# A chunked linear-attention mixer recast: sixteen heads at once in four 64-step blocks of 64x64 quadrant products

**Profile.** How to read it: one execution, slowest core, us unless ns; L and a number is a source line. 1 busy time by engine, 2 the same in 40 slices (tenths; PEclk the granted TensorE clock), 3 DMA queues, 4 the chain that set the end, 5 groups by cost and what they waited for, 6 DMA issues and landing times.

```text
span 4398.1 us, 59227 instructions
## 1 busy us (share of the span) xinstructions
PE 3987.0 (91%) x24546; PEld 3350.7 (76%) x24546; DVE 2699.5 (61%) x3887; ACT 1824.6 (41%) x2894; POOL 1539.8 (35%) x725
## 2 busy tenths in 40 slices
...
DMA packets 53469, 711.41 MB, mean 162 GB/s; under 512 B 5968, under 2 KB 8144, under 8 KB 10832
## 3 DMA queue, kind: packets, MB, share of 16 engines
...
## 4 chain that ended last, share of the span: by engine, by line
PE 74%; DVE 17%; ACT 5%; DMA 2%; issue 2%; POOL 1%; another core or an unknown queue 0%; SPq 0%; DVEq 0%; ACTq 0%; POOLq 0%
PE ps L360 41%; PE ps L361 20%; DMA ring<-in_ada 2%; DVE pieces L313 2%; PE ps L780 2%; ACT pieces L297 2%; PE ps L2387 1%; DVE r L1163 1%; DVE opa L561 1%; PE ps L2411 1%; PE ps L2404 1%; DVE scr L3287 1%; DVE scr L3283 1%; PE ps L634 0%; PE ps L2392 0%
## 5 line engine op out<-in xcount | busy, mean ns | idle before, releaser
L360 PE MATMUL ps<-opa,pieces 128*128 128x512 f32 x6192 | 2244.4, 406 | 70.3 <-DVE pieces L313 44.9
L331 POOL TENSOR_TENSOR pieces<-ring,pieces 128x1024 fp32r<-128x1024 f32 x539 | 1357.1, 2518 | 2471.1 <-ACT pieces L297 2461.4
L361 PE MATMUL ps<-opa,pieces 128*128 128x256 f32 x6192 | 1736.6, 280 | 0.0
L297 ACT ACTIVATE pieces<-ring 128x1024 fp32r<-128x1024 f32 (+1 forms) x1110 | 1098.6, 1036 | 858.4 <-PE ps L361 851.5
L360 PEld LDWEIGHTS ps<-opa,pieces 128*128 128x128 f32 x6192 | 1170.3, 189 | 363.5 <-issue 57.3
L361 PEld LDWEIGHTS ps<-opa,pieces 128*128 128x128 f32 x6192 | 1175.7, 190 | 9.0 <-issue 5.3
L360 PE MATMUL ps<-opb,pieces 128*128 128x512 f32 x2560 | 909.0, 396 | 17.1 <-DVE pieces L313 11.5
L313 DVE TENSOR_TENSOR pieces<-ring,pieces 128x1024 fp32r<-128x1024 f32 (+1 forms) x571 | 703.8, 1233 | 273.9 <-ACT pieces L297 271.2
L361 PE MATMUL ps<-opb,pieces 128*128 128x256 f32 x2560 | 725.6, 283 | 0.0
L360 PEld LDWEIGHTS ps<-opb,pieces 128*128 128x128 f32 x2560 | 483.0, 189 | 138.0 <-issue 15.1
L361 PEld LDWEIGHTS ps<-opb,pieces 128*128 128x128 f32 x2560 | 483.5, 189 | 0.1
...
## 6 DMA issues: line engine op xcount, KB each, us to landing
...
```

Source lines behind the costliest of these rows:

```text
L297: a.do.activation(K.parts_of(p)[0][:, s, :], w[:, s, :], ACT.Copy).then_inc(*K.hi.up((p, h)))
L331: g.do.tensor_tensor(lo[:, s, :], w[:, s, :], hi[:, s, :].bitcast(F), ALU.subtract).then_inc(*K.lo2.up(p))
L360: pe.do.matmul(b[:, 0:512], hi[:, k, :], op[:, 512 * k:512 * k + 512], start=i == 0, stop=False)
L361: t = pe.do.matmul(b[:, 0:256], lo[:, k, :], half(op, 0, k), start=False, stop=i == kt - 1)
```

**Old kernel.**

- median of 3 runs: 4395.52 us (4391.94 to 4397.96)
- span of the profiled execution: 4398.1 us
- TensorE busy (products / weight loads): 3987.0 us (91%) / 3350.7 us (76%)
- VectorE, ScalarE, GpSimd busy: 2699.5, 1824.6, 1539.8 us
- share of the chain that ended last: TensorE 74%, VectorE 17%, ScalarE 5%

**Computes.**

```python
def rwkv7_mixer(h, mu, w0, w2, a0, a2, g2, k_k, k_a, r_k, ln_w, ln_b):
    ...
    log_w = -jax.nn.softplus(-(w0 + jnp.tanh(wl) @ w2).astype(f32)) - 0.5
    decay = jnp.exp(-jnp.exp(log_w))
    a = jax.nn.sigmoid((a0 + al @ a2).astype(f32))
    g = (jax.nn.sigmoid(gl) @ g2).astype(f32)
    ...
    kk = k * k_k.astype(f32).reshape(B_HEADS, B_HEAD)
    kk = kk * lax.rsqrt(jnp.maximum(jnp.sum(kk * kk, axis=-1, keepdims=True), 1e-24))
    k = k * (1.0 + (a - 1.0) * k_a.astype(f32).reshape(B_HEADS, B_HEAD))
    def step(state, inp):
        r_t, w_t, k_t, v_t, kk_t, a_t = inp
        sa = jnp.einsum('bhvk,bhk->bhv', state, -kk_t)
        state = (state * w_t[:, :, None, :] + sa[..., None] * (kk_t * a_t)[:, :, None, :]
                 + v_t[..., None] * k_t[:, :, None, :])
        return state, jnp.einsum('bhvk,bhk->bhv', state, r_t)
    ...
    _, out = lax.scan(step, state0, (tm(r), tm(decay), tm(k), tm(v), tm(kk), tm(a)))
    # then a norm over each head's channels, ln_w, ln_b, the bonus term, times g
```

**Patch.** All sixteen heads go together through four blocks of 64 steps. An operand tile is 128 partitions x 8 x 64: two heads stand one above the other on the partitions, eight pairs side by side. `pe_by_head` makes one product for each head, 64x64 by 64x64, on the partitions 0 to 63 and 64 to 127 in turn, into one bank. The elementwise products with the decay, the norms and the low-rank maps are done for all heads (`*_columns`) and then for each block (`*_prepare`). In the loop, block n+1's inverse, block n's state and output, block n-1's norm and the preparation of block n+2 are stepped in rotation. The inverse takes three doubling levels on 16x16 parts and two joining steps, as before; the product that was a transpose of T is now a product with an identity. Each phase has banks of its own (4, 2, 1 and 1 of the eight). The norm takes its mean and square sum by reductions on VectorE over 64 values, and its scaling by eight short instructions on ScalarE, in place of products with a block of ones. The two ring slots lent to this stage are both given back at the last block's `oc`.

```diff
--- before.py
+++ after.py
...
+def chunk_of(x, n):
+    return x[:, :, 64 * n:64 * n + 64]
+def each(a):
+    return a[:, None, :].broadcast_to([P, 8, 64])
+def along(a):
+    return a[:, :, None].broadcast_to([P, 8, 64])
...
 def pool_rwkv(K):
...
+    g.do.dma_start(K.rc, K.D["rwkc"][:, 0:1920]).then_inc(*K.load["rwkc"].up("rwkc", 16))
+    g.wait_ge(*K.prod.of(("slab", "uq")))
+    g.do.dma_start(K.cmask, K.D["rwkc"][:, 1920:2432]).then_inc(*K.load["rwkc2"].up("rwkc2", 16))
+def pe_by_head(K, b, w, x, start=True, stop=True):
+    for i in range(8):
+        for par in range(2):
+            r = slice(64 * par, 64 * par + 64)
+            t = K.pe.do.matmul(b[r, 64 * i:64 * i + 64], w[r, i, :], x[r, i, :] if len(x.shape) == 3 else x[r, :],
+                               start=start, stop=stop)
+    return t
+def pe_by_head_sum(K, b, *terms):
+    for i in range(8):
+        for k, (w, x) in enumerate(terms):
+            for par in range(2):
+                r = slice(64 * par, 64 * par + 64)
+                t = K.pe.do.matmul(b[r, 64 * i:64 * i + 64], w[r, i, :], x[r, i, :], start=k == 0, stop=k == len(terms) - 1)
+    return t
+def bank8(K, key):
+    return r3(K.bank[key][:, 0:512], 8)
...
+def pe_columns(K):
...
+        t = pe.do.matmul(b[0:32, 0:256], K.ind[:, i, :], K.kksq[:, i, :], start=i == 0, stop=i == 7)
...
+def pe_turned(K, n):
...
+    pe_by_head(K, b, chunk_of(K.VV, n), K.i64).then_inc(*K.prod.up(("pVT", n)))
...
+    pe.do.matmul(b[:, 0:512], K.b64, flat(K.rkb[n % 2]), start=True, stop=True).then_inc(*K.prod.up(("prk", n)))
...
+    pe_by_head(K, b, K.aaA[n], K.i64).then_inc(*K.prod.up(("pBT", n)))
...
+    pe_by_head(K, b, K.kkA[n], K.i64).then_inc(*K.prod.up(("pKT", n)))
...
+def pe_inverse(K, n):
+    pe, a = K.pe, n % 3
+    T = K.T[n % 2]
+    pe.wait_ge(*K.dve.of(("Kt", n)))
+    b = pe_bank(K, K.bi, ("BA", n), (K.dve, ("Pd", n, 0)))
+    pe_by_head(K, b, K.aaA[n], K.A[a]).then_inc(*K.prod.up(("BA", n)))
+    b = pe_bank(K, K.bi, ("Q", n), (K.dve, ("X1", n)))
+    pe_by_head(K, b, K.A[a], K.aaA[n]).then_inc(*K.prod.up(("Q", n)))
+    b = pe_bank(K, K.bi, ("BR", n), (K.dve, ("BR", n)))
+    pe_by_head(K, b, K.aaA[n], K.RW[a]).then_inc(*K.prod.up(("BR", n)))
+    yield
+    pe.wait_ge(*K.dve.of(("Qd", n, 0)))
+    b = pe_bank(K, K.bi, ("P2", n), (K.act, ("Pd", n, 1)))
+    pe_by_head(K, b, K.Qd, K.Pd).then_inc(*K.prod.up(("P2", n)))
+    b = pe_bank(K, K.bi, ("Q2", n), (K.act, ("Qd", n, 1)))
+    pe_by_head(K, b, K.Pd, K.Qd).then_inc(*K.prod.up(("Q2", n)))
+    for name, x in (("KA", K.A), ("KR", K.RW)):
+        b = pe_bank(K, K.bi, (name, n), (K.dve, (name, n)))
+        pe_by_head(K, b, K.kkA[n], x[a]).then_inc(*K.prod.up((name, n)))
+    yield
+    pe.wait_ge(*K.act.of(("Qd", n, 1)))
+    pe.wait_ge(*K.dve.of(("T", n, 0)))
+    b = pe_bank(K, K.bi, ("P2T", n), (K.dve, ("T", n, 1)))
+    pe_by_head(K, b, K.Qd, T).then_inc(*K.prod.up(("P2T", n)))
+    b = pe_bank(K, K.bi, ("Q4", n), (K.act, ("Qd", n, 2)))
+    pe_by_head(K, b, K.Pd, K.Qd).then_inc(*K.prod.up(("Q4", n)))
+    b = pe_bank(K, K.bi, ("P4", n), (K.act, ("Pd", n, 2)))
+    pe_by_head(K, b, K.Qd, K.Pd).then_inc(*K.prod.up(("P4", n)))
+    yield
+    pe.wait_ge(*K.act.of(("Qd", n, 2)))
+    pe.wait_ge(*K.act.of(("Pd", n, 2)))
+    b = pe_bank(K, K.bi, ("Q8", n), (K.act, ("Qd", n, 3)))
+    pe_by_head(K, b, K.Pd, K.Qd).then_inc(*K.prod.up(("Q8", n)))
+    pe.wait_ge(*K.dve.of(("T", n, 1)))
+    b = pe_bank(K, K.bi, ("P4T", n), (K.dve, ("T", n, 2)))
+    pe_by_head(K, b, K.Qd, T).then_inc(*K.prod.up(("P4T", n)))
+    yield
+    pe.wait_ge(*K.act.of(("Qd", n, 3)))
+    pe.wait_ge(*K.dve.of(("T", n, 2)))
+    b = pe_bank(K, K.bi, ("P8T", n), (K.dve, ("T", n, 3)))
+    pe_by_head(K, b, K.Qd, T).then_inc(*K.prod.up(("P8T", n)))
+    yield
+    for j, X in enumerate((K.X0, K.X1)):
+        pe.wait_ge(*K.dve.of(("T", n, 3 + j)))
+        b = pe_bank(K, K.bi, ("pTt", n, j), (K.act, ("Tt", n, j)))
+        pe_by_head(K, b, T, K.i64).then_inc(*K.prod.up(("pTt", n, j)))
+        b = pe_bank(K, K.bi, ("pPx", n, j), (K.act, ("Px", n, j)))
+        pe_by_head(K, b, X, T).then_inc(*K.prod.up(("pPx", n, j)))
+        yield
+        pe.wait_ge(*K.act.of(("Px", n, j)))
+        b = pe_bank(K, K.bi, ("Tn", n, j), (K.dve, ("T", n, 4 + j)))
+        pe_by_head(K, b, K.Tt, K.Px).then_inc(*K.prod.up(("Tn", n, j)))
+        yield
+def act_inverse(K, n):
+    a = K.a
+    yield
+    a.wait_ge(*K.prod.of(("Q2", n)))
+    a.wait_ge(*K.dve.of(("T", n, 0)))
+    a.do.activation(K.Pd, bank8(K, ("P2", n)), ACT.Copy).then_inc(*K.act.up(("Pd", n, 1)))
...
+def dve_inverse(K, n):
+    v, T = K.v, K.T[n % 2]
+    v.wait_ge(*K.prod.of(("BA", n)))
+    v.do.tensor_tensor(K.Pd, bank8(K, ("BA", n)), each(K.u16), ALU.mult).then_inc(*K.dve.up(("Pd", n, 0)))
+    v.wait_ge(*K.prod.of(("Q", n)))
+    v.do.tensor_tensor(K.Qd, bank8(K, ("Q", n)), each(K.l16), ALU.mult).then_inc(*K.dve.up(("Qd", n, 0)))
+    v.wait_ge(*K.dve.of(("Pd", n, 0)))
...
+def pe_chunk(K, n):
+    pe, S, a, d = K.pe, K.S[(n - 1) % 2], n % 3, n % 2
+    b = pe_bank(K, K.bc, ("pRb", n), (K.act, ("Rb", n)))
+    pe.wait_ge(*K.act.of(("KT", n)))
+    pe.wait_ge(*K.dve.of(("T", n, 5)))
+    if n:
+        pe.wait_ge(*K.dve.of(("S", n - 1)))
+    pe_by_head_sum(K, b, *([(K.A[a], S)] if n else []), (K.KA[d], K.VTc[d])).then_inc(*K.prod.up(("pRb", n)))
+    yield
+    yield
+    b = pe_bank(K, K.bc, ("pUb", n), (K.act, ("Ub", n)))
+    pe.wait_ge(*K.act.of(("Rb", n)))
+    pe_by_head(K, b, K.T[d], K.Rb).then_inc(*K.prod.up(("pUb", n)))
+    yield
+    yield
+    pe.wait_ge(*K.act.of(("Ub", n)))
+    if n < 3:
+        b = pe_bank(K, K.bc, ("pS", n), (K.dve, ("Ss", n)))
+        pe_by_head_sum(K, b, (K.BTc[d], K.Ub), (K.KTc[d], K.VTc[d])).then_inc(*K.prod.up(("pS", n)))
+    yield
+    yield
+    b = pe_bank(K, K.bo, ("po", n), (K.dve, ("oc", n)))
+    pe_by_head_sum(K, b, *([(K.RW[a], S)] if n else []), (K.BR[d], K.Ub),
+                   (K.KR[d], K.VTc[d])).then_inc(*K.prod.up(("po", n)))
+    yield
+def dve_chunk(K, n):
...
+        v.do.tensor_tensor(K.Ss, bank8(K, ("pS", n)), K.S[(n - 1) % 2], ALU.add).then_inc(*K.dve.up(("Ss", n)))
...
+    v.do.tensor_tensor(K.S[n % 2], K.Ss, along(K.we[n % 3]), ALU.mult).then_inc(*K.dve.up(("S", n)))
...
+def pe_finish(K, n):
...
+    for _ in range(5):
+        yield
...
+    pe_by_head(K, b, K.oc, K.i64).then_inc(*K.prod.up(("py", n)))
+    yield
+def act_finish(K, n):
...
+    a.do.activation(K.osq, K.oc, ACT.Square).then_inc(*K.act.up(("osq", n)))
...
+    a.do.activation(K.ovar, K.ovar, ACT.Sqrt, bias=K.eps[64e-5], scale=1.0 / 64).then_inc(*K.act.up(("oroot", n)))
...
+    for i in range(8):
+        a.do.activation(K.oc[:, i, :], K.oc[:, i, :], ACT.Copy, scale=K.ovar[:, i:i + 1]).then_inc(*K.act.up(("on", n)))
...
+    for i in range(8):
...
+def dve_finish(K, n):
...
+    v.do.tensor_reduce(K.osum, bank8(K, ("po", n)), AX.X, ALU.add).then_inc(*K.dve.up(("osum", n)))
...
+    v.do.tensor_reduce(K.ovar, K.osq, AX.X, ALU.add).then_inc(*K.dve.up(("ovar", n)))
...
+    v.do.reciprocal(K.ovar, K.ovar).then_inc(*K.dve.up(("orstd", n)))
...
+def pe_rwkv(K):
+    pe_columns(K)
+    K.bi, K.bc, K.bo, K.bp = K.wide.part(0, 4), K.wide.part(4, 6), K.wide.part(6, 7), K.wide.part(7, 8)
+    together(pe_inverse(K, 0), pe_turned(K, 0))
+    for n in range(4):
+        together(*([pe_inverse(K, n + 1)] if n < 3 else []), pe_chunk(K, n), *([pe_finish(K, n - 1)] if n else []),
+                 *([pe_turned(K, n + 1)] if n < 3 else []))
+    together(pe_finish(K, 3))
```

More of the change, by code:

```diff
@@ L71, in take, with part @@
         return self.banks[j], (was[0].of(was[1]) if was else (sig.sem, 0))
+    def part(self, a, b):
+        p = Banks(self.banks[a:b])
+        p.free = self.free[a:b]
+        return p
 def together(*steps):
@@ L1569, in places2 @@
     w = K.place("rwkv", q, 16384)
[L1570 to L1574, removed]
     i0 = K.piece[K.first["mixout", 0]][4]
-    K.lent = {i0 + 1: ("S", 3, 1, 1), i0 + 2: ("mix", 3)}
+    K.lent = {i0 + 1: ("oc", 3), i0 + 2: ("oc", 3)}
     ra, rb = (K.ring[:, i % RING, :] for i in K.lent)
-    K.tr = [[a[:, o + 512 * i:o + 512 * i + 512].rearrange("p (c i n) -> p c i n", c=2, i=2) for i in range(3)]
-            for a, o in ((w, 10240), (ra, 0))]
@@ L1582, in places2 @@
[L1582 to L1594, removed]
@@ L1595, in places2 @@
-    K.Q, K.Qd, K.U_, K.Xm, K.Px = (K.scr[:, 512 * i:512 * i + 512] for i in range(2, 7))
+    eight = lambda a, k: r3(a[:, 512 * k:512 * k + 512], 8)
+    K.lwA, K.aaA, K.kkA = ([eight(w, 4 * a + n) for n in range(4)] for a in range(3))
+    K.by_chunk = [w[:, 2048 * a:2048 * a + 2048].rearrange("p (n i t) -> p i n t", n=4, i=8) for a in range(3)]
+    K.L, K.Wi = w[:, 6144:6656], eight(w[:, 6656:7168], 0)
+    K.Wp = w[:, 7168:7688].rearrange("p (i t) -> p i t", i=8)
+    u = w[:, 8192:16384]
@@ new lines, in places2 @@
+    K.LW = r3(u[:, 0:3072], 3)
```

(305 more changed lines are left out.)

314 lines of the change are left out of this document (72 added, 242 removed).

**Forecast.** TensorE with its short waits for evictions was taken to bound the stage; 28 + 37 + 144 + 18 + 12 gave about 239 us instead of 441, 202 less, so 4195 us, range 4130 to 4285.

**Outcome.** Faster: a run takes 5.8% less time than it did.

The changed kernel takes 4147.6 us (4143.1 to 4149.7, 4 runs) beside 4396.7 us for the kernel before: a ratio of 0.942, 95% interval 0.940 to 0.944, 249 us less.

A forecast was written before the change was run, and what follows sets the result against it.

The forecast's parts named there:

- the time of eight: Group of 16 64x64 products: if diagonal quadrants overlap, 8 x 0.11 = 0.9 us, about twice that at half clock.
- its way to lose: Mixer stage: no quadrant overlap, clock at half; group 3.4 us, block 113, stage 490, kernel 4445 us; slower 0.05.
- Phases side by side hide the waits: Loop: an eviction of 0.69 us is mostly covered by another phase's groups, leaving about 9 us of waits a block.
- a block at 48 us: Loop: about 31 groups, 39 us, plus about 9 us of waits; three blocks of 48 = 144 us.
- 1.25 us a group: Group of 16 products for all heads: time taken, between 0.9 us and about twice that at half clock.
- 9 us of waits a block: Loop: waits left in each block beside 39 us of groups, evictions being mostly covered.
- The first inverse: Ahead of the loop's three blocks: the first inverse runs alone, 37 us.
- the forecast 239 us: Whole mixer stage after the change: about 239 us against 441 us before, 202 us less.
- columns and first preparation: Start of the stage: column work and first preparation, 28 us.
- the last block's state: Stage's tail: the last block's state part, 18 us.
- its norm: Stage's tail: the last block's finish, 12 us.
- every microsecond saved in the stage leave the end: Kernel end: memory is idle during the stage, so its 202 us saved should shorten the kernel, to about 4195 us.

**Why the prediction was right in direction and range, and where its sizes were off.**

- **The main cause: products on the two diagonal quadrants alternate.** The prediction reasoned that two row halves already overlapped in the old trace, so 16 alternating 64x64 products would take the time of eight, 0.9 us at full clock. They take 0.93 us in the loop. With the same products in the order "first half, then second half" the kernel took 4364 us instead of 4148, and the mixer's stage 401 us instead of 186: of the 255 us by which the change shortened the stage, 215 go with that order alone. The Trainium skill, "TensorE: Matmul & The Clock Gate", section "Part 3: Packing small matmuls — row/col tiling", says that matmuls at different tile positions run concurrently in the array. The trace agrees: with the same extra products between the groups and the same granted clock of 1.00, a group took 1.08 us alternating and 1.83 us with one half after the other.

- **That order also keeps the clock, which the prediction had only as its way to lose.** It said that quadrants without overlap and a clock at half would give 4445 us. With one half after the other just this happened, more mildly: TensorE was busy for 325 of 330 us at a granted clock of 0.50 (1.2 GHz), a group took 2.68 us instead of the feared 3.4, and the time was 4364 us. Of the 1.75 us a group loses there, about half is the missing overlap and half the clock: at the same clock of 0.50, before it rose, the changed kernel's first groups took 1.73 us alternating, so 0.95 us is overlap and 0.80 us (from 1.73 to 0.93) is clock. With full-size products added between the groups this order reached a clock of 1.00, and a group took 1.83 us. Why the order alone leaves the clock at 0.50 the runs do not show.

- **Phases side by side hide the waits: right, and worth some 60 us.** With the phases of a step one after another on every engine the kernel took 4208 us; TensorE then waited 24 us for the preparation instead of 9, and 24 us for the norm's scalings instead of 14. With this and the sorted order together the kernel took 4433 us, slower than the kernel before at 4405: at the half clock that goes with that order, the unmasked products and longer tiles gain nothing without the overlap and the rotation.

- **The step that was mis-sized: a block at 48 us.** The prediction took 1.25 us a group, a value between its 0.9 us at full clock and twice that at half, and 9 us of waits a block. The trace has 0.93 us a group at full clock and a mean clock of 0.97 over the three blocks: TensorE is busy for 92 us of them instead of the forecast 117, and idle for only 5.6 us instead of 27, so that they took 97.8 us instead of 144. The first inverse, by the same error, took 27.7 us instead of 37. These two terms are 55 us, and account for the 53 us by which the stage came out shorter than the forecast 239 us. The other terms held: columns and first preparation 30.9 us (28), the last block's state 17.7 us (18), its norm 11.7 us (12).

- **Memory and the end.** The prediction let every microsecond saved in the stage leave the end, as the memory is idle there. This held. The stage shrank by 255 us and the profiled span by 256.

- **The old clock was a price of its own.** The old stage ran at a mean clock of 0.76. Two extra 128x128 products put ahead of each of 80 waits raised the clock to 0.85 and made the old kernel 25 us faster although it did more work.
